# Two of the value slabs of a fused encoder block: bf16 copies written in the second pass over the rows instead of the first

## The chip, the cores and the metric

The kernel runs on the 8 cores of one Trainium2 chip. Each core works on 2 of the 16 sequences with the whole set of weights, and no data passes between cores. The metric is the device time of the slowest core in microseconds (us); the median of several runs is given.

## The reference

Input and output are 16 sequences of 2048 positions with 1024 channels, fp32. What matters here is the second half of the layer, the gated MLP:

```python
h = rms_norm(x, norm2_g)
gate, val = split(h @ ffn_w_up, 2)            # 1024 -> 2 x 3072
gate = causal_dwconv(gate, conv_w, conv_b)    # width 3
x = x + (gelu(gate) * val) @ ffn_w_down       # 3072 -> 1024
```

Before it stands a token mixer: a combined projection (lru_x, lru_gate, q, k, v), a recurrent unit on one half of the channels, differential attention on the other, and an output projection. A final RMSNorm ends the layer.

## The kernel before, in words

**Work and order.** A core's 4096 positions are cut into 8 groups of 512. TensorE's dense work is a list of units (`units`), laid out window by window by `window(f)` (line 1223): for group f the output projection, 12 gate units, the next group's lru_x and lru_gate, 8 value units, 12 more gate units, 16 more value units, the q (and later k and v) units of group f+2, then five of the eight down-projection units; the other three stand in the next window. Each dense unit is 8 matmuls of 512 columns (24 for a down unit). Attention of group f+1 is woven in between at a pace measured in units.

**Weights.** They don't fit in SBUF. They are cut into slabs: 19 slabs `a` of 128 x 4096 (5 for the input projection, 2 for the output projection, 6 for the gate half, numbers 7 to 12, and 6 for the value half, numbers 13 to 18) and 8 slabs `d` of 128 x 3072 for the down projection. A slab `a` serves four units. Slabs pass through a ring of three slots (`ring`), so the load of a slab goes out when the slab three places before it has been used up.

**First pass and later passes.** The weights come as fp32 in DRAM (`wa`, `wd`) and are used as bf16. In the first pass (`n in fresh` in `loader`, line 1290) SP loads a slab `a` as fp32 in two halves of 1 MB into one of two staging buffers (`stage_load`, line 648; the buffers are slots of `xp`), POOL casts each half into the ring (L1313), and SP stores the bf16 slab to a scratch tensor in DRAM (`wa16`, named `sa_d` in the code; the profile calls it `wa`, too). In all later passes SP loads the bf16 slab, 1 MB, from there. Slabs `d` go another way: the first use loads them by a casting DMA on POOL's queue straight from fp32 into the ring, and `store_down` (line 1344) stores them from the ring to `wd16`. In the trace all loads of a slab, from either source, have the line L133 and are called `ring<-wa` or `ring<-wd`; the staging loads are `xp<-wa`, the stores `wa<-ring` and `wd<-ring`.

**The planner.** No order is left to the hardware: `Flow.run` is a list scheduler in Python that keeps an estimate of when each engine is free and each result is ready, and always emits the operation that could start earliest. Each engine then executes its instructions in that order and waits on semaphores. DMAs are planned in `Sched.dma` (line 118): SP's queue is one serial wire at 300e3 bytes per us, POOL's one at 220e3, they delay one another where they overlap, and a transfer lands 4 us after its end on the wire. A POOL cast of 2048 columns is planned at 2.23 us. A DMA instruction occupies its queue's engine until its semaphores are met, so what stands behind it on SP or POOL waits as well.

**Fillers.** Where the planner expects TensorE to wait for over 0.7 us (over 2.2 us from 330 us of its own clock on), `fill` (line 237) emits matmuls of a constant tile (`ones` by `ones`, L1447) for 85% of the expected gap, to keep the engine busy. They are real instructions with a fixed number.

**Other lines named below.** L765 is a dense unit's matmuls (projection, gate, value), L789 those of a down unit, L1111 attention scores, L1145 attention's second product, L1133 the exponential on ScalarE. L609 and L617 are squares and their sums for the norms; L968 and L977 copy the gate convolution's two halo columns on POOL; L970 moves a gate unit from PSUM on ScalarE; L957 is the last product of the recurrent unit on POOL.

Of the kernel before, what the change touches and what calls it, by code (L numbers as in the profile page):

```python
# [305 lines left out]
def o_act(cols, fn, reads, writes, tset=None):  # L306
    return ("op", "act", t_act(cols), fn, reads, writes, tset, 0.1)
# [6 lines left out]
def o_pool(cols, fn, reads, writes, two=True, dur=None):  # L314
    return ("op", "pool", t_pool(cols, two) if dur is None else dur, fn, reads, writes, None, 0.05)
# [82 lines left out]
def build(nseq, S, pk_off, npar, st_off, nst):  # L398
# [6 lines left out]
    wa_d = nc.dram_tensor("wa", [19, 128, 4096], F32, kind="ExternalInput").ap()  # L405
# [4 lines left out]
    sa_d = nc.dram_tensor("wa16", [19, 128, 4096], BF16).ap()  # L410
# [3 lines left out]
    with ExitStack() as st:  # L414
# [4 lines left out]
        ring = T("ring", [128, NRING, 4096], BF16)  # L419
# [55 lines left out]
        b_ring = nb("ring", NRING)  # L475
        b_sa = nb("sa", 19)
# [27 lines left out]
        SL_IN, SL_OUT, SL_UP = 0, 5, 7  # L504
# [60 lines left out]
        P_T, P_SMALL, P_EV, P_D, P_BG = 0, 1, 2, 3, 5  # L565
# [188 lines left out]
        def rv(r):  # L754
            if r < NRING:
                return ring[:, r, :]
            return aT[:, HOME[r]:HOME[r] + 8, :].rearrange("p a b -> p (a b)")

        def b_rv(r):
            return [b_ring[r]] if r < NRING else b_aT[HOME[r]:HOME[r] + 8]  # L760
# [526 lines left out]
        pre_ring = {}  # L1287
        PRE_RING = {0: (0, None), 1: (2, None), 2: (1, None), 3: (3, None), 4: (3, 3), 5: (4, None), 6: (3, 4)}

        def loader():  # L1290
            for n, (kind, i) in enumerate(slabs):
                if n in PRE_RING:
                    r, behind = PRE_RING[n]
                    if behind is not None:
                        yield need(("slab_end", behind))
                else:
                    r = yield get("ring")
                if n in fresh:
                    for half in range(2):
                        yield need(("st", i, half))  # L1300
                        sb = staged[(i, half)]
                        dst = rv(r)[:, half * 2048:half * 2048 + 2048]
                        if isinstance(sb, list):
                            src, b_src = tL[:, sb[0]:sb[0] + 4, 0:G], b_L[sb[0]:sb[0] + 4]
                            dst = dst.rearrange("p (a b) -> p a b", a=4)
                        else:
                            src = xp[:, 4 + 2 * sb:6 + 2 * sb, :, :].rearrange("p a b c -> p (a b c)")
                            b_src = b_x[4 + 2 * sb] + b_x[5 + 2 * sb]
                        if n == 0 and half == 1:
                            yield o_act(2048, lambda e, dst=dst, src=src: e.activation(out=dst, in_=src, func=AF.Copy),  # L1310
                                        b_src, b_rv(r))
                        else:
                            yield o_pool(2048, lambda e, dst=dst, src=src: e.tensor_copy(out=dst, in_=src), b_src,  # L1313
                                         b_rv(r), two=False)
                        if isinstance(sb, list):
                            for s_ in sb:
                                yield put("L", s_)
                        else:
                            yield put("st", sb)
                    if n == max(fresh):  # L1320
                        yield mark(("st_free",))
                    ring_of[n] = r
                    yield mark(("slab", n))
                    pre_ring[i] = r
                    if n not in (0, 1, 2, 4):
                        yield ("dma", "sp", sa_d[i], rv(r)[:, 0:4096], b_rv(r), [b_sa[i]], 1 << 20)
                    continue
                if kind == "a":
                    yield ("dma", "sp", ring[:, r, :], sa_d[i], [b_sa[i]], [b_ring[r]], 1 << 20)
                elif b_sd[i].w is None:  # L1330
                    yield ("dma", "pool", ring[:, r, 0:3072], wd_d[i], [], [b_ring[r]], 3 << 19,
                           {"max_dma_last_dim": 4096})
                    yield ("go", store_down(i, r), P_D)
                else:
                    yield ("dma", "sp", ring[:, r, 0:3072], sd_d[i], [b_sd[i]], [b_ring[r]], 3 << 18)
                ring_of[n] = r
                yield mark(("slab", n))

        def give_back(n, r):
            yield need(("stored", slabs[n][1]))  # L1340
            if r < NRING:
                yield put("ring", r)

        def store_down(i, r):
            yield ("dma", "sp", sd_d[i], ring[:, r, 0:3072], [b_ring[r]], [b_sd[i]], 3 << 18)
# [5 lines left out]
        def dense():  # L1351
            for i, (kind, g, k) in enumerate(units):
# [52 lines left out]
                if slab_end[n] == i:  # L1405
                    yield mark(("slab_end", n))
                    if n in PRE_RING and r < NRING:
                        yield ("go", give_back(n, r), P_D)
                    elif r < NRING:
                        yield put("ring", r)  # L1410
# [49 lines left out]
        fl.go(setup(), P_SMALL)  # L1460
        fl.go(opening(), P_D)
        fl.go(loader(), P_D)
        fl.go(dense(), P_D)
        for g in range(ngrp):
# [25 lines left out]
def layout(inputs, nseq, S, ncores):  # L1490
    pk, stp = pack_params(inputs)
    params = pk.build()
    stage = stp.build()
    key = (nseq, S)
    if key not in _CACHE:
        _CACHE[key] = build(nseq, S, pk.off, pk.n, stp.off, stp.n)[0]
    nc = _CACHE[key]
    f32 = lambda a: np.asarray(a, np.float32)
    x = f32(inputs["x"])
    w_in, w_out = f32(inputs["w_in"][0]), f32(inputs["w_out"][0])  # L1500
    w_up, w_dn = f32(inputs["ffn_w_up"][0]), f32(inputs["ffn_w_down"][0])
    cols = [w_in[:, i * 512:(i + 1) * 512] for i in range(5)] + [w_out[:, i * 512:(i + 1) * 512] for i in range(2)]
    cols += [w_up[:, i * 512:(i + 1) * 512] for i in range(12)]
    wa = np.ascontiguousarray(np.stack([slab_of(c) for c in cols]))
    wd = np.ascontiguousarray(np.stack([slab_of(w_dn[:, i * 128:(i + 1) * 128]) for i in range(8)]))
    in_maps = []
    for c in range(ncores):
        xs = x[c * nseq:(c + 1) * nseq].reshape(nseq * S // G, G, 8, 128).transpose(0, 3, 2, 1)
        in_maps.append({"x": np.ascontiguousarray(xs), "wa": wa, "wd": wd, "params": params, "stage": stage})
    return nc, in_maps  # L1510
# [15 lines left out]
```

How the kernel before makes its waits and increments, by code:

```python
            def body(e):  # L154
                for fn, waits, sem, inc in self.prog[k]:
                    for s, v in waits:
                        e.wait_ge(self.sems[s], v)
                    if fn is not None:
                        ins = fn(e)
                        ins.then_inc(self.sems[sem], inc)
```

## Time and profile before

| | |
|---|---|
| median of 3 runs | 1855.85 us (1855.73 to 1857.02) |
| the profiled execution | 1858.44 us |
| its span on the slowest core | 1856.9 us (cores: 1851.3 to 1856.9) |
| TensorE busy | 1755.5 us, 95% |
| VectorE, ScalarE, POOL busy | 1113.0, 1064.1, 524.8 us |
| DMA moved | 306.52 MB, mean 165 GB/s |

All times in the sections below are microseconds from the start of the span of that one execution, on its slowest core. The span is the time from the first to the last instruction. A busy engine is one that executes an instruction; for TensorE that takes in the fillers. A bracket behind a row of a timeline names how long the engine had been idle before it and what released it.

### The profile page before, as it was taken

How to read it: one execution, taken by the hardware profiler on the slowest of the kernel's cores; microseconds unless marked ns; L12 is line 12 of the kernel's file. 1: busy time of each engine (PE TensorE's matmuls, PEld its weight loads, DVE VectorE, ACT ScalarE, POOL GpSimd, SP SyncE). 2: the span in 40 equal slices, each digit the busy share in tenths (PEclk: the TensorE clock that was granted, in tenths of full speed). 3: DMA queues.
4: the chain of work that ended last, by engine and by line, in shares of the span. 5: the costliest groups of instructions: out<-in, count | busy, mean ns of one | idle time of the engine just before them, and what ended most of it. 6: DMA issues, size and time to landing. Idle time of an engine off the chain costs nothing.

```text
span 1856.9 us, 33265 instructions; the slowest of 8 cores (1851.3 to 1856.9 us)
## 1 busy us (share of the span) xinstructions
PE 1755.5 (95%) x9943; PEld 910.1 (49%) x10130; DVE 1113.0 (60%) x2162; ACT 1064.1 (57%) x1832; POOL 524.8 (28%) x694
## 2 busy tenths in 40 slices
PE   9888989999899999999999999999989999899998
PEld 6445445554455544544444544555445554454445
DVE  3875887257851487536882488615884157753653
ACT  4574566447864578734573466635685457842641
POOL 2443343133511244113610334112441122203210
PEclk9999999999999999999999999999999999999999
DMA  9885587976343253434625354432624334244543
GB/s 290 261 236 172 176 270 247 217 180 196 123 156 129 103 199 120 154 133 143 230 95 179 137 182 159 153 131 103 227 104 158 114 109 155 90 159 159 182 142 131
DMA packets 56142, 306.52 MB, mean 165 GB/s; under 512 B 5792, under 2 KB 7968, under 8 KB 32288
## 3 DMA queue, kind: packets, MB, share of 16 engines
q1 hardware_dynamic: 52768, 298.10, 47.9%
q0 software_dynamic: 3200, 6.29, 2.3%
q8 instruction: 86, 1.41, 0.3%
q14 instruction: 88, 0.72, 0.1%
HBM read 266.62 MB, written 44.04 MB: 167 GB/s over the span
## 4 chain that ended last, share of the span: by engine, by line
PE 82%; issue 6%; DVE 5%; ACT 3%; DMA 3%; POOL 1%; DVEq 0%; SPq 0%; ACTq 0%; POOLq 0%
PE pb L765 38%; PE pb L789 18%; PE pb L781 6%; PE pb L1111 6%; PE pb L1145 6%; PE pb L1377 2%; PE pb L773 2%; PE pb L1447 2%; DMA ring<-wd 1%; PE pb L588 1%; ACT PT L1133 1%; DMA tG<-stage 1%; DVE H L626 1%; ACT tG L974 1%; PE pb L914 1%
## 5 line engine op out<-in xcount | busy, mean ns | idle before, releaser
L765 PE MATMUL pb<-H,ring 128*128 128x512 bf16 x3686 | 857.4, 381 | 34.4 <-ACT tG L974 14.3
L765 PEld LDWEIGHTS pb<-H,ring 128*128 128x128 bf16 x3784 | 361.2, 98 | 452.8 <-issue 56.6
L1133 ACT ACTIVATE PT<-pb 128x512 bf16<-128x512 f32 (+3 forms) x640 | 314.7, 532 | 289.8 <-PE pb L1111 125.2
L789 PE MATMUL pb<-aT,ring 128*128 128x512 bf16 (+1 forms) x1568 | 347.2, 369 | 3.4 <-DMA ring<-wd 1.4
L617 POOL TENSOR_TENSOR tN<-tN 128x512 f32<-128x512 f32 x147 | 192.8, 1312 | 534.8 <-ACT tN L608 523.4
L1004 DVE TENSOR_TENSOR xp<-pb,xp 128x512 f32<-128x512 f32 x125 | 86.2, 690 | 302.2 <-PE pb L789 228.1
L789 PEld LDWEIGHTS pb<-aT,ring 128*128 128x128 bf16 x1608 | 153.2, 98 | 154.8 <-issue 4.7
L1111 PE MATMUL pb<-qz,KT 128*128 128x512 bf16 (+3 forms) x627 | 185.0, 348 | 23.3 <-ACT PT L1133 19.1
L608 ACT ACTIVATE tN<-xp 128x512 f32<-128x512 f32 x162 | 101.3, 629 | 179.4 <-DVE xp L1004 156.8
L1145 PE MATMUL pb<-Va,PT 128*128 128x129 bf16 x2176 | 187.6, 220 | 14.4 <-DVE tO L1181 9.4
L991 DVE TENSOR_TENSOR aT<-pb,aT 128x512 bf16<-128x512 f32 x192 | 130.9, 686 | 115.4 <-PE pb L765 106.5
L1145 PEld LDWEIGHTS pb<-Va,PT 128*128 128x128 bf16 x2176 | 152.2, 98 | 79.7 <-issue 18.0
L1130 DVE TENSOR_TENSOR pb<-pb,prm 128x256 f32<-128x256 f32 (+1 forms) x304 | 105.5, 376 | 125.8 <-PE pb L1111 118.8
L981 DVE SCALAR_TENSOR_TENSOR tG<-tG,prm 128x512 f32<-128x512 f32 x192 | 149.5, 785 | 29.7 <-ACT tG L974 28.4
L981 DVE SCALAR_TENSOR_TENSOR aT<-tG,prm 128x512 bf16<-128x512 f32 x192 | 156.1, 818 | 10.7 <-DVE tG L966 0.9
L974 ACT ACTIVATE tG<-pb,prm 128x512 f32<-128x512 f32 x192 | 149.0, 783 | 10.0 <-DVE aT L981 4.9
L977 POOL COPY fhalo<-tG 128x2 f32<-128x2 f32 x192 | 73.6, 385 | 271.1 <-ACT tG L970 266.2
L970 ACT ACTIVATE tG<-pb 128x512 f32<-128x512 f32 x192 | 115.8, 604 | 57.5 <-PE pb L765 30.1
L1111 PEld LDWEIGHTS pb<-qz,KT 128*128 128x128 bf16 x640 | 62.4, 98 | 102.3 <-issue 38.8
L626 DVE SCALAR_TENSOR_TENSOR H<-xp,prm,tN 128x512 bf16<-128x512 f32 x120 | 90.0, 813 | 19.7 <-ACT tN L601 19.7
L781 PE MATMUL pb<-mixT,ring 128*128 128x512 bf16 x434 | 101.0, 379 | 0.7
L917 ACT ACTIVATE tL<-pb,sm 128x512 f32<-128x512 f32 x64 | 43.7, 686 | 88.5 <-PE pb L914 77.2
(107 smaller groups left out, 1647.6 us busy)
## 6 DMA issues: line engine op xcount, KB each, us to landing
ring<-wa SPq DMA_DIRECT2D x128, 1024.0 KB, 4.9
ring<-wd SPq DMA_DIRECT2D x56, 768.0 KB, 4.2
xp<-wa SPq DMA_DIRECT2D x36, 1024.0 KB, 8.5
xp<-x SPq DMA_DIRECT2D x64, 512.0 KB, 8.8
wa<-ring SPq DMA_DIRECT2D x15, 1024.0 KB, 10.6
out<-xp SPq DMA_DIRECT2D x28, 512.0 KB, 6.9
ring<-wd POOLq DMA_DIRECT2D x8, 768.0 KB, 11.5
wd<-ring SPq DMA_DIRECT2D x8, 768.0 KB, 8.3
```

The lines of the kernel that those rows point to most:

```text
L617: fn = lambda e: e.tensor_tensor(out=tN[:, acc, :], in0=tN[:, acc, :], in1=tN[:, sq, :], op=ALU.add)
L626: yield o_dve(G, lambda e, d=d, src=src: e.scalar_tensor_tensor(out=hd[0][:, d, :], in0=src, scalar=pv(gname, d, d + 1), in1=tN[:, rb, :], ...
L765: last = e.matmul(banks[bank][:], lhsT=rv(r)[:, kk * 512 + c * 128:kk * 512 + (c + 1) * 128], rhs=hd[0][:, kk, :], start=(kk == 0), stop=( ...
L781: last = e.matmul(banks[bank][:], lhsT=rv(r)[:, kk * 512 + c * 128:kk * 512 + (c + 1) * 128], rhs=mixT[:, kk, :], start=(kk == 0), stop=(k ...
L789: last = e.matmul(banks[bank][:, 0:hi - lo], lhsT=rv(r)[:, kk * 128:(kk + 1) * 128], rhs=aT[:, kk, lo:hi], start=(kk == 0), stop=(kk == 23))
L970: yield o_act(G, lambda e: e.activation(out=tG[:, gb, 2:514], in_=banks[bank][:], func=AF.Copy), [b_ps[bank]], [b_G[gb]])
L974: yield o_act(G, lambda e: e.activation(out=tG[:, ga, 0:G], in_=banks[bank][:], func=AF.Identity, scale=w(2), bias=pv("fcb", fc, fc + 1)), ...
L981: yield o_dve(G, lambda e, j=j, dst=dst: e.scalar_tensor_tensor(out=dst, in0=tG[:, gb, j:j + G], scalar=w(j), in1=tG[:, ga, 0:G], op0=ALU. ...
L991: yield o_dve(G, lambda e: e.tensor_tensor(out=aT[:, fc, :], in0=banks[bank][:], in1=aT[:, fc, :], op=ALU.mult), [b_ps[bank], b_aT[fc]], [ ...
L1111: yield o_pe(t_pe(N), lambda e, bank=bank, N=N, slot=slot, h=h, jj=jj, c=c, i0=i0: e.matmul(banks[bank][:, 0:N], lhsT=KT[:, slot, h, jj * ...
L1133: yield o_act(N, lambda e: e.activation(out=PT[:, p, 0:N], in_=banks[bank][:, 0:N], func=AF.Exp), [b_ps[bank]], [b_PT[p]], "exp")
L1145: last = e.matmul(banks[ab][:, off:off + 129], lhsT=PT[:, p, (il - i0) * 128:(il - i0 + 1) * 128], rhs=Va[:, slot * 4 + j % 4, h, 0:129], ...
```

## The change

The two value slabs with the numbers 15 and 18 (the third and the sixth of the six) are no longer stored to `wa16` in the first pass. In the second pass, where the loader finds that such a slab has no bf16 copy, it loads it by a casting DMA on POOL's queue from the fp32 weights into the ring (2 MB read, 1 MB written), and starts a new chain `store_late` that stores the slab from the ring to `wa16` on SP's queue once it has landed. From the third pass on both slabs are loaded as the others are. The planner is told 2 MB at POOL's rate for the load.

```diff
+        LATE = (SL_UP + 8, SL_UP + 11)
+
         def loader():
...
-                    if n not in (0, 1, 2, 4):
+                    if n not in (0, 1, 2, 4) and i not in LATE:
                         yield ("dma", "sp", sa_d[i], rv(r)[:, 0:4096], b_rv(r), [b_sa[i]], 1 << 20)
                     continue
-                if kind == "a":
+                if kind == "a" and b_sa[i].w is None:
+                    yield ("dma", "pool", ring[:, r, :], wa_d[i], [], [b_ring[r]], 1 << 21, {"max_dma_last_dim": 4096})
+                    yield ("go", store_late(i, r), P_D)
+                elif kind == "a":
                     yield ("dma", "sp", ring[:, r, :], sa_d[i], [b_sa[i]], [b_ring[r]], 1 << 20)
...
+        def store_late(i, r):
+            yield ("dma", "sp", sa_d[i], ring[:, r, :], [b_ring[r]], [b_sa[i]], 1 << 20)
```

## Rows read from the trace of the kernel before

**Rows 1.** The page's head: span, then busy time and instructions of TensorE.

```profile
span 1856.9 us, 33265 instructions; the slowest of 8 cores (1851.3 to 1856.9 us)
...
PE 1755.5 (95%) x9943; PEld 910.1 (49%) x10130; DVE 1113.0 (60%) x2162; ACT 1064.1 (57%) x1832; POOL 524.8 (28%) x694
```

**Rows 2.** Busy time by stretch: stretch, length, engines, clock, DMA share, GB/s.

```profile
262.00:343.00 81.00, 71.41 (x441) 41.17 (x449) 55.64 (x115) 47.57 (x84) 26.94 (x22) 0.98 0.84 237
478.00:501.00 23.00, 20.26 (x122) 10.52 (x123) 19.36 (x33) 20.97 (x41) 10.05 (x23) 1.00 0.26 93
513.00:533.00 20.00, 19.69 (x133) 10.65 (x135) 12.66 (x24) 16.99 (x32) 2.47 (x3) 1.00 0.30 107
```

**Rows 3.** The same for the fillers of L1447 alone (TensorE, then weight loads).

```profile
262.00:343.00 81.00, 10.63 (x74) 10.20 (x74) 0.98 0.84 237
```

**Rows 4.** Timeline of TensorE, first pass: start, duration, what.

```profile
300.86 1.33 PE L1447 MATMUL pb<-ones 128*128 128x128 f32 x10
...
311.70 1.11 PE L1447 MATMUL pb<-ones 128*128 128x128 f32 x8
...
333.64 1.89 PE L789 MATMUL pb<-aT,ring 128*128 128x512 bf16 x8 [1.37 <-DMA ring<-wd]
...
339.98 0.89 PE L1447 MATMUL pb<-ones 128*128 128x128 f32 x6
...
341.41 1.05 PE L1447 MATMUL pb<-ones 128*128 128x128 f32 x8
```

**Rows 5.** Timeline of SP's queue, first pass, issues.

```profile
273.14 0.43 SPq L133 DMA_DIRECT2D wa<-ring  x1
281.56 2.62 SPq L133 DMA_DIRECT2D xp<-wa  x2
...
309.01 0.33 SPq L133 DMA_DIRECT2D wa<-ring  x1
...
310.45 4.23 SPq L133 DMA_DIRECT2D xp<-x  x4
```

**Rows 6.** Timeline of POOL, first pass: last casts of slabs five and six, second down load.

```profile
291.62 1.89 POOL L1313 CAST ring<-xp 128x2048 bf16<-128x2048 f32 x1 [0.60 <-DMA xp<-wa]
...
307.04 1.89 POOL L1313 CAST ring<-xp 128x2048 bf16<-128x2048 f32 x1
...
321.99 0.78 POOL L133 DMA_DIRECT2D ring<-wd  x1 [8.02 <-PE pb L1111]
```

**Rows 7.** The chain that ended last, in order of time: the first down slab.

```profile
313.04 20.35 DMA ring<-wd
```

**Rows 8.** Casting loads on POOL: the one of 321.99; all eight, issue (ns) and landing.

```profile
ring<-wd POOLq DMA_DIRECT2D x1, 768.0 KB, 17.2
...
L133 POOL DMA_DIRECT2D ring<-wd x8: 772/778/925, 313.0 to 390.5; - x8
...
DMA to landing us min/median/max: 7.4/11.5/20.4
```

**Rows 9.** Timeline of SP's queue, second pass, four of the slab loads.

```profile
478.31 0.32 SPq L133 DMA_DIRECT2D ring<-wa  x1
...
500.75 0.32 SPq L133 DMA_DIRECT2D ring<-wa  x1
...
512.39 0.32 SPq L133 DMA_DIRECT2D ring<-wa  x1
...
532.65 0.32 SPq L133 DMA_DIRECT2D ring<-wa  x1
```

**Rows 10.** Timeline of POOL, second pass.

```profile
476.42 1.26 POOL L617 TENSOR_TENSOR tN<-tN 128x512 f32<-128x512 f32 x1
...
478.23 1.72 POOL L617 TENSOR_TENSOR tN<-tN 128x512 f32<-128x512 f32 x1
...
517.12 1.16 POOL L957 TENSOR_TENSOR mixT<-gg,tL 128x512 bf16<-128x512 bf16 x1 [15.01 <-DVE tL L946]
```

**Rows 11.** Timeline of ScalarE, second pass.

```profile
482.09 0.60 ACT L970 ACTIVATE tG<-pb 128x512 f32<-128x512 f32 x1 [1.13 <-POOL tG L968]
```

## The prediction, made before the change was run

> **What bounds the kernel now.** I read the page's head first. The profiled execution took 1858.44 us around a span of 1856.9 us, of which TensorE is busy 1755.5 us [rows 1]. What is left to win is the 101 us in which it waits, and the matmuls that do no work. Next I asked for the stretch in which the two stores leave, from 262 us (sixth gate slab, then val slabs three to six, the q slab, the first down-projection slabs) to 343 us. TensorE is busy 71.41 of 81 us there and the DMA engines 0.84 of the time [rows 2]. But 10.63 us of that busy time are the ones-by-ones fillers [rows 3]: matmuls that the planner writes into the program where it expects TensorE to have nothing to do. The stretch therefore has 9.59 us of idle time and 10.63 us of fillers, 20.2 us that compute nothing.
>
> The timeline shows where the fillers stand [rows 4]: ten (1.33 us) right ahead of the fifth val slab, eight (1.11 us) ahead of the sixth, six and eight (0.89 and 1.05 us) ahead of the second down slab. They are fixed in the program, so they cost their time even if the chip has the data already. It has: the second cast of slab five ended at 291.62 + 1.89 = 293.5 us and TensorE began its fillers at 300.86; the second cast of slab six ended at 308.9, the fillers began at 311.70 [rows 4, 6]. So the planner's own DMA model is slower than the chip here, and **what a removed store is worth is decided by what it does to the plan, not to the wire**. One place is a real wait: the first down slab, issued at 313.04, takes 20.35 us to land and stands on the chain that ended last [rows 7]; TensorE waited 1.37 us for it [rows 4].
>
> **The change, part by part.** Slabs are still loaded as fp32 and cast in the first pass; only the two stores move.
>
> *Third slab's store leaves the first pass.* It is issued at 273.14, behind the loads of slab four and ahead of those of slab five at 281.56 [rows 5]. On the chip those loads wait for staging space, not for the store, so nothing is won there directly. In the plan SP's wire is one serial resource: two halves and a store are 3 x 3.5 = 10.5 us a slab by the constants in the code, while the two staging buffers alone (3.5 on the wire, 4.0 to land, 0.15, a cast of 2.23) allow a slab every 9.9 us. The store's absence therefore advances the later loads by between 0.6 and 3.5 us in the plan. Fillers ahead of slabs five and six that can go: 1.33 + 1.11 = 2.44 us at most, nothing at least. I take half, **1.2 us**, since the lower of the two plan figures is the one that the staging buffers allow in a steady cycle.
>
> *Sixth slab's store leaves.* SP held it until 309.01, when its cast was done; behind it stand the q reload and the four loads of x [rows 5]. The first down slab then shares the wire with all of them. One transfer of 1 MB fewer at the 237 GB/s of the stretch [rows 2] is about 4 us of wire. The 1.37 us wait goes (I take **1.4**; at least 0). In the plan the x loads and the second down slab (issued 321.99, landed after 17.2 us, at 339.2 [rows 6, 8]) come up to 3.5 us earlier, more than the 1.94 us of fillers ahead of it; I take **1.9**, between 0 and 1.94. The slab had landed when those fillers began, so they are pure cost today. What is late next: TensorE's waits for the softmax tiles and for VectorE, which remain.
>
> *Second pass, two SP loads become casting loads on POOL.* The nearest rows are the eight casting loads of the down weights: 0.78 us of POOL each, landing after 7.4, 11.5 and 20.4 us (minimum, median, maximum) for 768 KB [rows 8]. A slab here has 4096 columns against 3072, so by 4/3: 1.04 us of POOL, landing in 9.9, 15.3 or 27.2 us (estimates from these rows). The cover: a load is issued when the slab three before it has ended, so the issue times on SP also mark the slabs. The third slab's load goes at 478.31 and it is first used when slab five's load goes, at 500.75: 22.4 us of cover. The sixth's goes at 512.39 and it is used at 532.65: 20.3 us [rows 9]. The median, with 1.04 us of issue, fits under both with 6.0 and 3.9 us to spare. So I cost the landing at nothing; without the cover it would be 15.3 us each.
>
> POOL executes in order, and at 478 us it is busy end to end with sums of squares and halo copies [rows 10]. A load that waits there for TensorE and then issues for 1.04 us holds up the halo copies, and ScalarE already waited 1.13 us for one of these at 482.09 [rows 11]. TensorE may see between 0 and 1.0 us of it; I take **0.5**. At 512 us POOL has 2.47 us of work in 20 [rows 2]; nothing there.
>
> *Two late stores on SP.* The third slab's store waits for the landing, near 478.3 + 1 + 15.3 = 494.6; if it stands ahead of the fourth slab's load, that load goes some 4 us later and still has until 512.39 [rows 9]: nothing. The extra reads fall where the DMA engines are 0.26 to 0.30 busy [rows 2]: nothing. The slot itself is refilled three slabs later, over 10 us behind the store: nothing.
>
> **Sum:** 1.2 + 1.4 + 1.9 - 0.5 = 4.0 us less. Against the profiled execution's 1858.44 that is 1854.4; the median of the runs shown lies 2.6 us below that execution, so the forecast for the median is 1855.85 - 4.0 = **1851.9 us**. The bounds of the terms alone run from 5.7 us won to 1.0 us lost. A measurement of this kernel can tell about 0.2%, 3.7 us, from no change; the forecast lies just past that.
>
> **The rivals.**
>
> *Hidden anyway.* The plan is held by the staging buffers, the fillers stay or turn into idle time ahead of VectorE and ScalarE, and only the 1.4 us wait goes, less the 0.5 on POOL: 1855.85 - 0.9 = 1855. For it: TensorE's other waits in the stretch end on VectorE and ScalarE, not on DMA. Against: the fillers stand right ahead of new slabs.
>
> *The casting load is late.* The point is a landing over 22.4 us for the third slab or 20.3 for the sixth, counted from the free slot. At the worst landing, 27.2, TensorE waits 4.8 + 6.9 = 11.7 us, less the 4.0 won: 1855.85 + 7.7 = 1863.6. A smaller form needs no slow wire: if the sixth load stands on POOL behind the mixing product that waited until 517.12 [rows 10], it issues near 518.3 and lands at 518.3 + 1.0 + 15.3 = 534.6, 2 us late. Against: the 20.35 us landing came beside six other transfers, and this stretch has little traffic.
>
> *POOL kept from issuing by VectorE.* Between 478 and 501 us VectorE is busy 19.36 of 23 us [rows 2], by the code mostly with the gate convolution's taps and the norm's scaling, which read two operands from SBUF. If such work held the casting load's issue until it let up near 501, the slab would land near 501 + 1 + 15.3 = 517, 16.5 us late, and the kernel would take 1855.85 + 16.5 - 4.0 = 1868. Against it: in that same stretch a POOL sum took 1.72 us against 1.26 for the one before [rows 10], a delay of half a microsecond, not a stop. The Trainium skill ("SBUF — State Buffer", the box on VectorE blocking software-generated DMA) says that POOL cannot write descriptors while VectorE holds the port pair that they share, and advises issuing from another queue; this speaks against the change. The rows agree with a slowing, not with a blockade.
>
> **How the numbers follow.** Chances: the forecast 0.46 (its own range 1846 to 1852.1), hidden anyway 0.38 (1852.1 to 1859), the late load 0.11, the blocked issue 0.05. The low end takes half of the 20.2 us that compute nothing in the stretch, since everything that the planner places behind it may be ordered anew: 1855.85 - 10 = 1846. The high end takes a late load of some 7 us less the gain: 1859. Outside lie most of the late load, the blocked issue and a few hundredths below 1846, together under 0.2. Faster by over 0.2%: 0.46; within 0.2%: 0.38; slower: 0.16.
>
> **What would show it.** Right: no stores of the third and sixth slab ahead of 310 us; the q reload before 309; fewer than the 10.63 us of fillers of now between 262 and 343 us; no wait of TensorE for the first down slab; two more POOL loads near 474 and 508 us landing in 10 to 16 us; no wait of TensorE on them. The window that ends with the last q unit should close 1 to 3 us earlier, and the lead should hold to the end. Wrong: the fillers unchanged (hidden anyway), a TensorE wait that ends on a load from the fp32 weights (late), a POOL issue of many microseconds (blocked), or a lead at 343 us that is gone by 560 us, which would be a loss in the second pass that I have put at half a microsecond.

## The result, and the profile after

The changed kernel takes 0.9945 of the time of the one before, with a 95% interval of 0.9925 to 0.9964: 10.2 us less, between 6.7 and 13.9. Three of its five runs were slowed by a lower clock on one die or both, so their plain median (1994.35 us) says nothing; the other two took 1846.94 and 1845.64 us, and the ratio comes from those. The forecast was 1851.9 us, 4.0 us less: right in direction, and under half of the size.

The page of the profiled execution (1846.94 us) reads as follows: head, parts 1 and 5.

```profile
span 1845.1 us, 33422 instructions; the slowest of 8 cores (1838.8 to 1845.1 us)
...
PE 1765.5 (96%) x10112; PEld 909.8 (49%) x10112; DVE 1109.8 (60%) x2162; ACT 1064.6 (58%) x1832; POOL 528.2 (29%) x696
...
L789 PE MATMUL pb<-aT,ring 128*128 128x512 bf16 (+1 forms) x1608 | 352.9, 369 | 0.0
```

The slowest core is core 5 here and was core 0 before, so the comparisons below set a core against the same core. That matters for the 101 us of [rows 1], too: core 0's trace before lacks matmul records (9943 for 10130 weight loads), and what they would fill counts as idle there. On core 5, whose trace has all 10130, TensorE was busy 1771.7 of 1855.8 us before, and its span less its busy time went from 84 to 80 us; the other 6 us are busy time. POOL issued two instructions more (694 before), the two casting loads. TensorE no longer waits for a down slab (last column of L789; on core 5 it was 0.2 us before).

**The first pass** shows the signs that the forecast named. SP's queue on core 5 (start, duration, what), first before, then after. The store of 307.00 is slab six's, that of 294.06 slab five's; after, no store stands between it and the q reload.

```profile
307.00 0.33 SPq L133 DMA_DIRECT2D wa<-ring  x1
307.52 0.32 SPq L133 DMA_DIRECT2D ring<-wa  x1
307.93 3.01 SPq L133 DMA_DIRECT2D xp<-x  x4
```

```profile
294.06 0.36 SPq L133 DMA_DIRECT2D wa<-ring  x1
298.39 0.33 SPq L133 DMA_DIRECT2D ring<-wa  x1
302.26 5.88 SPq L133 DMA_DIRECT2D xp<-x  x4
```

The sixth slab's store held this queue until 307.00, and x was loaded from 307.93 (309.01 and 310.45 on core 0, [rows 5]); now the q reload goes 9.1 us earlier and x is loaded from 302.26. TensorE at the second down slab, first in the kernel before, core 5, then after, the same core:

```profile
334.59 1.89 PE L789 MATMUL pb<-aT,ring 128*128 128x512 bf16 x8
336.31 0.59 PE L1111 MATMUL pb<-qz,KT 128*128 128x512 bf16 x2
336.75 0.22 PE L1145 MATMUL pb<-Va,PT 128*128 128x129 bf16 x1
336.80 0.89 PE L1447 MATMUL pb<-ones 128*128 128x128 f32 x6
337.53 0.86 PE L1111 MATMUL pb<-qz,KT 128*128 128x512 bf16 x2
338.24 1.05 PE L1447 MATMUL pb<-ones 128*128 128x128 f32 x8
339.12 0.38 PE L1111 MATMUL pb<-qz,KT 128*128 128x512 bf16 x1
339.34 1.89 PE L789 MATMUL pb<-aT,ring 128*128 128x512 bf16 x8
```

```profile
334.29 1.89 PE L789 MATMUL pb<-aT,ring 128*128 128x512 bf16 x8
336.02 0.59 PE L1111 MATMUL pb<-qz,KT 128*128 128x512 bf16 x2
336.45 1.89 PE L789 MATMUL pb<-aT,ring 128*128 128x512 bf16 x8
```

From the last eight matmuls of the first down slab to the first eight of the second it was 339.34 - 334.59 = 4.75 us and is 2.16: 2.6 us less. The fourteen fillers are gone, and so are three of the five score matmuls that stood there (they come later). Over the stretch, the fillers of core 5 went from 9.53 us to 6.96, from 74 to 46 (the windows view for their line alone, before and after). In the program 18 are gone: these fourteen, and four of the ten ahead of the fifth slab. The other ten stood at 261.93 before and now end ahead of 262.

```profile
262.00:343.00 81.00, 9.53 (x74) 8.91 (x74) 0.98 0.93 255
```

```profile
262.00:343.00 81.00, 6.96 (x46) 6.83 (x46) 0.98 0.82 226
```

**The second pass** holds the larger part. Its two casting loads on POOL (core 5), with the busy times of the stretch around the second (TensorE, weight loads, VectorE, ScalarE, POOL, clock, DMA share, GB/s), the landing of each in us, and SP's load of the slab two places behind the third one, which goes out when that slab is first used:

```profile
477.01 0.81 POOL L133 DMA_DIRECT2D ring<-wa  x1
...
500.68 0.74 POOL L133 DMA_DIRECT2D ring<-wa  x1 [7.67 <-PE pb L765]
```

```profile
500.00:502.00 2.00, 2.00 (x11) 0.94 (x10) 2.00 (x5) 2.00 (x2) 0.74 (x1) 1.00 0.00 0
```

```profile
ring<-wa POOLq DMA_DIRECT2D x1, 1024.0 KB, 9.8
...
ring<-wa POOLq DMA_DIRECT2D x1, 1024.0 KB, 9.0
```

```profile
491.08 17.04 SPq L133 DMA_DIRECT2D ring<-wa  x2
```

They land at 486.8 and 509.7, and TensorE waits for neither. The cover was shorter than the prediction read it, 14.1 us for the third slab (491.08 - 477.01) and 19.1 for the sixth (used at 519.74): the first load stood on POOL behind sums of squares and halo copies. It was issued 6.2 us after the start of the matmuls that follow on the freed slab (470.8); before, SP issued it 0.3 us after these (475.12 and 474.8). What changed for TensorE is the order around the window's last batch of gelu. Core 5 before: VectorE, ScalarE, TensorE.

```profile
495.19 5.38 DVE L626 SCALAR_TENSOR_TENSOR H<-xp,prm,tN 128x512 bf16<-128x512 f32 x8
...
502.25 1.45 ACT L974 ACTIVATE tG<-pb,prm 128x512 f32<-128x512 f32 x2 [1.79 <-DVE sm L1165]
503.72 1.28 ACT L855 ACT_TABLE_LOAD   x1
...
503.18 3.61 PE L765 MATMUL pb<-H,ring 128*128 128x512 bf16 x16 [1.91 <-ACT tG L974]
508.23 0.84 PE L1145 MATMUL pb<-Va,PT 128*128 128x129 bf16 x12 [1.45 <-DVE tO L1181]
```

Core 5 after:

```profile
504.79 5.39 DVE L626 SCALAR_TENSOR_TENSOR H<-xp,prm,tN 128x512 bf16<-128x512 f32 x8
...
495.93 1.28 ACT L855 ACT_TABLE_LOAD   x1
...
496.51 8.80 PE L765 MATMUL pb<-H,ring 128*128 128x512 bf16 x40
505.15 0.84 PE L1145 MATMUL pb<-Va,PT 128*128 128x129 bf16 x12
```

L626 is the scaling that ends the input norm of the fourth group, first read by the q units at the window's end. Before, these eight instructions stood on VectorE ahead of the last taps of the gate convolution. ScalarE's L974, which writes the tile that the taps work on, waited 1.79 us for VectorE, and the batch of gelu stands behind it (its table load was at 503.72). TensorE waited twice for what VectorE had pushed back: 1.91 us for L974 and 1.45 us for L1181, a step of attention's output that VectorE does between those taps. After, the same eight stand behind the batch, which starts 7.8 us earlier (4.0 of them are the lead that this core already had at 471 us), and TensorE runs 40 matmuls on end. From 470 to 560 us TensorE's waits on core 5 add up to 5.9 us before and 1.8 after.

The leads by segment say how much each place is worth. I number the dense matmuls (projection, gate, value, down) of a core in the order of execution, from 0 on, and take the start of the same one in both traces: the 880th (334.59 us on core 5 before, 334.29 after), the 1360th (471.15 and 467.15) and the 1760th (590.55 and 580.46). The lead is the difference; a segment's lead is what is gained inside it. On cores 1, 3, 5 and 7 every trace holds all of these matmuls, in one order; some of the others lack records. The table holds the experiments below, too; a star marks a core whose granted clock fell between 460 and 520 us in that run. In the trace before it fell on cores 1 and 5 of the four.

```
us gained            fillers  880 to 1360    1360 to 1760: cores
                              (all four)       1      3      5      7
changed kernel         582    3.70 to 3.73   5.92   4.40   6.09   4.41
third only             596    0.00           1.51   0.00   0.00* -1.64*
sixth only             586    3.70 to 3.73   5.92   4.41   6.08   4.40
first pass only        582    3.70 to 3.72   5.92   4.40   6.10   4.39
second pass only       600    0.00           1.52  -1.69*  0.05* -1.57*
norm behind batch      600    0.00           4.19*  2.46*  4.25*  2.47*
norm ahead again       582    3.48 to 3.72   3.13  -0.06*  1.63*  1.63
store behind reload    586    2.50 to 2.53   1.51  -1.51*  1.68  -1.69*
norm behind, all       552    3.70 to 3.72   5.91   4.40   6.10   4.40
no fillers there       568    0.00           1.52  -1.68*  0.00*  0.00
both, no fillers       496    3.70 to 3.72   5.93   4.40   6.09   4.41
```

The clock is read from the windows view (its column ahead of the DMA share). Core 5 before, with TensorE's timeline at that place, and then both for the same place on core 3 before:

```profile
480.00:482.00 2.00, 1.76 (x9) 0.81 (x10) 1.18 (x3) 2.00 (x5) 0.70 (x6) 0.73 0.00 0
482.00:484.00 2.00, 2.00 (x6) 0.68 (x5) 0.66 (x1) 1.94 (x4) 0.37 (x3) 0.50 0.00 0
```

```profile
480.24 0.38 PE L1111 MATMUL pb<-qz,KT 128*128 128x512 bf16 x1 [1.72 <-ACT PT L1133]
...
480.80 3.49 PE L765 MATMUL pb<-H,ring 128*128 128x512 bf16 x8
```

```profile
482.00:484.00 2.00, 2.00 (x17) 1.21 (x16) 1.60 (x4) 2.00 (x5) 0.52 (x3) 1.00 0.00 0
```

```profile
480.41 0.38 PE L1111 MATMUL pb<-qz,KT 128*128 128x512 bf16 x1 [1.75 <-ACT PT L1133]
...
480.94 1.89 PE L765 MATMUL pb<-H,ring 128*128 128x512 bf16 x8
```

Both cores had the same two waits for a softmax tile, 0.32 and some 1.7 us. On core 5 the clock then stood at half (1.2 GHz) and eight matmuls took 3.49 us; on core 3 it stayed at 2.4 GHz and they took 1.89. The fall costs 1.6 us, which is the step between the starred and the other cells of the table. With that known the rows become plain: at an equal clock the changed kernel gains 4.4 us in this segment, and on cores where the clock had fallen before and doesn't now, 1.5 to 1.7 us more.

### The profile page after: what moved, and what is told of

It reads as the page before. It is cut to its first block, busy times and chain, and to the rows that moved or that the text cites. A ratio compares the mean times of both kernels' runs of the same rounds, so it can differ in the third digit from the quotient of the medians.

```text
span 1845.1 us, 33422 instructions; the slowest of 8 cores (1838.8 to 1845.1 us)
## 1 busy us (share of the span) xinstructions
PE 1765.5 (96%) x10112; PEld 909.8 (49%) x10112; DVE 1109.8 (60%) x2162; ACT 1064.6 (58%) x1832; POOL 528.2 (29%) x696
## 4 chain that ended last, share of the span: by engine, by line
PE 85%; DVE 5%; issue 5%; ACT 4%; DMA 1%; POOL 1%; DVEq 0%; ACTq 0%; SPq 0%; POOLq 0%
PE pb L765 40%; PE pb L789 18%; PE pb L1111 6%; PE pb L781 6%; PE pb L1145 6%; PE pb L1455 3%; PE pb L1385 2%; PE pb L773 2%; DMA tG<-stage 1%; PE pb L588 1%; ACT PT L1133 1%; ACT tG L974 1%; DVE H L626 1%; PE pb L914 1%; DVE tL L887 1%
## 5 line engine op out<-in xcount | busy, mean ns | idle before, releaser
L765 PE MATMUL pb<-H,ring 128*128 128x512 bf16 x3784 | 868.7, 381 | 26.8 <-ACT tG L974 12.8
L789 PE MATMUL pb<-aT,ring 128*128 128x512 bf16 (+1 forms) x1608 | 352.9, 369 | 0.0
L789 PEld LDWEIGHTS pb<-aT,ring 128*128 128x128 bf16 x1608 | 153.4, 98 | 153.3 <-issue 2.9
L1111 PE MATMUL pb<-qz,KT 128*128 128x512 bf16 (+3 forms) x640 | 188.8, 348 | 19.9 <-ACT PT L1133 15.3
L974 ACT ACTIVATE tG<-pb,prm 128x512 f32<-128x512 f32 x192 | 149.1, 782 | 7.7 <-DVE aT L981 4.4
L626 DVE SCALAR_TENSOR_TENSOR H<-xp,prm,tN 128x512 bf16<-128x512 f32 x120 | 88.0, 797 | 21.2 <-ACT tN L601 20.1
```

Of the source, the lines that this page charges most:

```text
L626: yield o_dve(G, lambda e, d=d, src=src: e.scalar_tensor_tensor(out=hd[0][:, d, :], in0=src, scalar=pv(gname, d, d + 1), in1=tN[:, rb, :], ...
L765: last = e.matmul(banks[bank][:], lhsT=rv(r)[:, kk * 512 + c * 128:kk * 512 + (c + 1) * 128], rhs=hd[0][:, kk, :], start=(kk == 0), stop=( ...
L789: last = e.matmul(banks[bank][:, 0:hi - lo], lhsT=rv(r)[:, kk * 128:(kk + 1) * 128], rhs=aT[:, kk, lo:hi], start=(kk == 0), stop=(kk == 23))
L974: yield o_act(G, lambda e: e.activation(out=tG[:, ga, 0:G], in_=banks[bank][:], func=AF.Identity, scale=w(2), bias=pv("fcb", fc, fc + 1)), ...
L1111: yield o_pe(t_pe(N), lambda e, bank=bank, N=N, slot=slot, h=h, jj=jj, c=c, i0=i0: e.matmul(banks[bank][:, 0:N], lhsT=KT[:, slot, h, jj * ...
```

## The experiments

Each was run beside the kernel before on the same chip; ratios are to that kernel, with a 95% interval. `...` in an edit marks lines left out.

**Third slab only.** From the changed kernel:

```diff
-        LATE = (SL_UP + 8, SL_UP + 11)
+        LATE = (SL_UP + 8,)
```

> Only the third value slab is stored late; the sixth keeps its store in the first pass. Theory A (the gain is the sixth slab's store alone: it leaves SP's queue and the DMA wire ahead of the first down slab; the second window's gain follows from it by a new order of instructions): within 1 us of the kernel before, ratio 0.9995 +- 0.0010, lead at the end of the second window under 1 us. Theory B (each late slab brings its share): about half of the 10 us, ratio 0.997. Theory C (the casting loads of the second pass themselves loosen something there): some 2 to 3 us, all of it in the second window.

Measured: 0.9984 [0.9958, 1.0011]; four fillers fewer (596 for 600), nothing gained from the 880th matmul to the 1360th, and behind it only the difference of the clock. Those fillers stood ahead of the 768th, before the table begins. There the step from the 767th matmul to the 768th went from 2.44 us to 1.99 on all four cores; by the 848th 0.1 to 0.2 us of it were left. The third slab's store was all but free.

**Sixth slab only.** `LATE = (SL_UP + 11,)`.

> Only the sixth value slab is stored late; the third keeps its store in the first pass. Theory A: nearly the whole gain, 9 to 10.5 us, ratio 0.9945 to 0.995, with about 4 us of it by the end of the first window and 5 in the second. Theory B: about half, ratio 0.997. Theory C: 4 us of the first window and half of the second window's 5, ratio 0.9965.

Measured: 0.9947 [0.9927, 0.9966], and the same leads as the whole change, cell by cell. All of the gain behind the 880th matmul is the sixth slab's.

**First pass only.** In the kernel before; neither slab is stored, and later passes load the neighbouring slab's copy in its place, so their traffic is that of the kernel before.

```diff
...
-                    if n not in (0, 1, 2, 4):
+                    if n not in (0, 1, 2, 4) and i not in LATE:
...
                 if kind == "a":
+                    i = i - 1 if i in LATE else i
```

> The first-pass half of the change alone: neither of the two slabs is stored at all, and all later passes load the neighbouring slab's bf16 copy in their place by SP as before, so the products with these two slabs use other weights from the second pass on; no casting loads, no late stores. Theory A: the whole gain, 9 to 11 us, ratio 0.9945, including the 5 us in the second window, though nothing changes there but the order. Theory C: only the first window's 4 us, ratio 0.998.

Measured: 0.9929 [0.9896, 0.9961], and again the same leads. The gain is made by what leaves the first pass, in the second window too, where this kernel has neither casting loads nor late stores.

**Second pass only.** In the kernel before; both stores stay, and the first reload of the two slabs is a casting load.

```diff
...
+                if kind == "a" and i in LATE and i not in recast:
+                    recast.add(i)
+                    yield ("dma", "pool", ring[:, r, :], wa_d[i], [], [b_ring[r]], 1 << 21, {"max_dma_last_dim": 4096})
-                if kind == "a":
+                elif kind == "a":
```

> The second-pass half alone: both slabs are stored in the first pass as before, and in the second pass they are loaded by the casting transfers on POOL's queue instead of by SP; no late stores. Theory A: no difference, ratio 1.000 +- 0.0010 (it would show a cost of up to 1 us if POOL's extra issues held up the halo copies). Theory C: 5 us faster in the second window, ratio 0.997.

Measured: 0.9990 [0.9967, 1.0012]. On core 5, where the clock fell in both kernels, the second segment differs by 0.05 us; the other three cells are the clock's 1.5 to 1.7. The casting loads cost nothing and win nothing.

**Norm behind the batch, in the kernel before.** No store moves. The exponential of the fourth group's norm, and with it the scalings, wait in the plan for the window's last batch of gelu (the chain of this norm is `rstd_of`; "gelu" is marked where the batch is issued).

```diff
...
             yield put("bank", bk)
+            if hold is not None:
+                yield need(hold)
...
-            rb = yield from rstd_tail(st_["acc"])
+            rb = yield from rstd_tail(st_["acc"], ("gelu", g - 2, 5) if g == 3 else None)
```

> The kernel before, with all stores where they were, and one order changed in the second window: the input norm of the fourth group (its exponential on ScalarE and with it the eight scalings on VectorE) is held back until the window's last GELU batch is through. If the second window's 5 us come from that order alone: first window unchanged, 4 to 6 us won in the second, ratio 0.997. If they come from something that the removed stores do to the DMA traffic: no change, ratio 1.000.

Measured: 0.9977 [0.9968, 0.9986], 4.3 us less (2.6 to 5.9). In its trace (core 5) the batch comes at 497.97, and the scalings behind it:

```profile
497.97 1.28 ACT L857 ACT_TABLE_LOAD   x1
...
507.99 4.72 DVE L628 SCALAR_TENSOR_TENSOR H<-xp,prm,tN 128x512 bf16<-128x512 f32 x7
```

Its clock fell on all four cores of the table. On cores 1 and 5, where it had fallen before as well, the gain is 4.2 us; on 3 and 7 it is 2.5, and 2.5 + 1.6 = 4.1. So this one order, with every store where it was, gives nearly all of the 4.4 us.

**Norm ahead again, in the changed kernel.** The opposite: the last batch waits in the plan until the fourth group's norm is scaled.

```diff
                 yield need(("batch", f))
+                if f == 1:
+                    yield need(("h1", 3))
```

> The changed kernel with that order undone: the second window's last GELU batch waits until the norm's eight scalings of the fourth group are emitted. If the order is the cause: the first window's 4 us stay, of the second's 5 us some 3 to 5 are lost again, ratio to the kernel before 0.9965 to 0.998. If it is not: as the changed kernel, 0.9945.

Measured: 0.9965 [0.9953, 0.9977]. The first segment keeps its 3.7 us, and the second falls from 4.4 to 1.6 (core 7, with no fall of the clock in either kernel). Core 5 shows how: VectorE's last tap, the scalings ahead of the batch, TensorE's wait behind them, and then the clock.

```profile
497.15 0.75 DVE L983 SCALAR_TENSOR_TENSOR aT<-tG,prm 128x512 bf16<-128x512 f32 x1
...
498.42 5.38 DVE L626 SCALAR_TENSOR_TENSOR H<-xp,prm,tN 128x512 bf16<-128x512 f32 x8
...
504.80 5.30 PE L765 MATMUL pb<-H,ring 128*128 128x512 bf16 x16 [3.00 <-DVE aT L993]
```

```profile
506.00:508.00 2.00, 2.00 (x6) 0.64 (x5) 1.09 (x3) 0.43 (x2) 0.00 (x0) 0.50 1.12 210
```

Taking the order away costs 2.8 us, giving it wins 4.2. The two needn't be equal: here the scalings stand ahead of the batch but behind the last tap, which is not the order of the kernel before.

**Store behind the reload.** In the kernel before, the sixth slab's store is still made in the first pass, but SP issues it behind the q reload instead of ahead of it.

```diff
...
+                    if i == SL_UP + 11:
+                        behind_q.append((i, r))
-                    if n not in (0, 1, 2, 4):
+                    elif n not in (0, 1, 2, 4):
...
+                    for i_, r_ in behind_q:
+                        yield ("dma", "sp", sa_d[i_], ring[:, r_, :], [b_ring[r_]], [b_sa[i_]], 1 << 20)
+                    behind_q.clear()
```

> The kernel before, with the sixth slab's store kept in the first pass but issued on SP behind the reload of the q slab, not ahead of it. It tells the order on SP's queue from the bytes on the wire. If the place in the queue makes the first window's gain: 2 to 4 us won, ratio 0.998 to 0.9985, the fillers ahead of the second down slab gone, the norm's order in the second window as before, and so none of the second window's 5 us. If the bytes make it: ratio 1.000.

Measured: 0.9984 [0.9974, 0.9993], 3.0 us less; 2.5 us in the first segment, all of it at the second down slab, the same fourteen fillers gone; nothing in the second. In its trace the reload goes at 294.61 and the store at 303.56:

```profile
294.61 0.33 SPq L133 DMA_DIRECT2D ring<-wa  x1
303.56 0.32 SPq L133 DMA_DIRECT2D wa<-ring  x1
303.98 2.91 SPq L133 DMA_DIRECT2D xp<-x  x4
```

Of the 3.7 us, then, 2.5 belong to the place of the store in SP's order and 1.2 to its being absent; most of these 1.2 are won in the sixteen matmuls behind that spot (by the 904th the changed kernel has 3.4 us and this one 2.4). The place alone gives no better order in the second window; the store's absence does.

**Norm behind the batch in every window**, in the changed kernel: the edit above with `g >= 3`.

> The changed kernel, with the input norm held back behind the last GELU batch in all windows from the second on (groups four to eight), not only where the changed plan happens to do so. If the order is the cause and holds in the other windows too: another 5 to 11 us, ratio to the kernel before 0.989 to 0.992. If the second window is special: as the changed kernel, 0.9945.

Measured: 0.9916 [0.9903, 0.9929], 15.6 us less; four runs from 1841.82 to 1842.87 us. The leads up to the 1760th matmul are those of the changed kernel, and 4.7 to 6.7 us more come behind it, where the changed kernel stands between 1.6 us lost and 0.2 won. The interval touches that of the changed kernel (0.9925 to 0.9964); the traces tell the two apart.

**No fillers there.** In the kernel before, the planner writes no filler while its clock for TensorE is between 270 and 320 us.

```diff
+        if 270 < free < 320:
+            return
```

> The kernel before, with no fillers where the planner's own clock stands between 270 and 320 us: those ahead of the fifth and sixth value slab and of the second down slab are left out (4.4 us of matmuls in the trace of before), all else is as before. If they were pure cost on the chip, because the data was there already, 3 to 4.4 us are won in the first window and nothing in the second, ratio 0.998. If the chip waits for the data anyway: idle time takes their place, ratio 1.000.

Measured: 0.9987 [0.9952, 1.0022], 32 fillers fewer, and nothing gained. Around the eighteen ahead of the fifth and sixth slab (760th to 848th matmul) it is 0.0 and 0.1 us lost on cores 3 and 5, and 1.3 and 1.4 on cores 1 and 7, where the clock fell there. At the second down slab of core 3 the fourteen are gone and the time isn't:

```profile
335.99 1.89 PE L791 MATMUL pb<-aT,ring 128*128 128x512 bf16 x8
337.71 0.59 PE L1113 MATMUL pb<-qz,KT 128*128 128x512 bf16 x2
338.14 0.22 PE L1147 MATMUL pb<-Va,PT 128*128 128x129 bf16 x1
338.93 0.86 PE L1113 MATMUL pb<-qz,KT 128*128 128x512 bf16 x2 [0.57 <-ACT PT L1135]
340.42 0.38 PE L1113 MATMUL pb<-qz,KT 128*128 128x512 bf16 x1 [0.63 <-ACT PT L1135]
340.64 1.89 PE L791 MATMUL pb<-aT,ring 128*128 128x512 bf16 x8
```

340.64 - 335.99 = 4.65 us, against 4.75 with fillers on the same core. The score matmuls that the plan has put ahead of the slab wait for the exponential (L1135) to free their banks. The fillers covered that wait; the order of the score matmuls is what costs.

**Both: norm behind every batch, and no fillers** (from 240 to 320 us of the planner's clock), in the changed kernel.

> The changed kernel with the norm held back in all windows and without the fillers between 240 and 320 us of the planner's clock (7.3 us of matmuls in the changed kernel's trace). If both causes are right and independent: the 0.9916 of the held norm and a further 2 to 6 us, ratio to the kernel before 0.9885 to 0.9905. If the fillers' places turn into waits: 0.9916.

Measured: 0.9886 [0.9811, 0.9961], too wide to be told from the run with fillers (0.9916); its leads in the two segments are the same to 0.02 us.

## Why the prediction was right or wrong

**What bounds the kernel: right in the main.** The stores changed the time where the matmuls came in another order: the sixth's by its place in SP's order and by its absence, the third's hardly. The wait for the first down slab alone is one of the chip and not of the plan. The sizes read from [rows 1] and [rows 2] were too large, since core 0's trace lacks matmul records: the 101 us that TensorE waits are 84 on core 5, and the 9.59 us idle from 262 to 343 (441 matmuls for 449 weight loads) are 5.7 there.

**Third slab, 1.2 us: wrong, 0.1 to 0.2.** Four fillers of ten went ahead of the fifth slab and none ahead of the sixth; the 0.45 us that this saved there were mostly given back ahead of the sixth, and nothing of it shows behind the 880th matmul.

**First down slab, 1.4 us: the wait went, but the size is that of one core.** It was 1.37 us on core 0, 0.19 on core 5 and 0.64 in the mean of the eight. In the seven kernels in which the sixth slab's store doesn't stand ahead of the reload, TensorE waits for this slab on no core of any trace; in the five in which it does, it waits 0.2 to 1.7 us on 14 of 40. The store behind the reload is enough for that.

**Second down slab, 1.9 us: right place, wrong reason.** It gave 2.6 us at that spot and 3.7 by the 1360th matmul. But "pure cost today" fell with the run without fillers: they filled waits for the exponential. What ended was an order, in which the plan had pulled score matmuls forward to bridge a late slab.

The three terms of the first pass add up to 4.5 us, and from the 760th matmul to the 1360th the four cores gained 4.1 to 5.4. That this fits is luck: one term was 1 us too large, another 1.8 too small.

**Casting loads, -0.5 us and no wait: 0.5 too much.** They landed in 9.8 and 9.0 us, at the lower end of the estimate (9.9 to 27.2) or under it. With covers of 14.1 and 19.1 us, that left 4.3 and 10.0; at the estimate's median of 15.3 the third slab would have been late. What held the first load up was POOL's own work ahead of it, not the other way round, and no copy was delayed so that TensorE saw it: the second-pass-only kernel differs by 0.05 us. The two late stores cost nothing, as forecast; the first-pass-only kernel has none and the same leads. The rivals of a late load and of a blocked one fell with this, and "hidden anyway" fell with the fillers that went. The second load was issued in 0.74 us while VectorE was busy for the whole of 500 to 502 us. The Trainium skill ("SBUF — State Buffer", the box on VectorE blocking software-generated DMA) says that POOL can't write descriptors while VectorE runs an operation that holds their shared ports; this trace shows no such stop with the VectorE work that stands here, and no run here tried other work.

**The step that failed** is the second pass as a whole: "TensorE may see between 0 and 1.0 us of it; I take 0.5". I priced there what the change adds, and put a new order of everything else at nothing. But the planner orders anew whatever comes behind a change, and without the sixth slab's store in the first pass it put one norm behind a batch of gelu instead of ahead. That was worth 4.4 us, and up to 1.7 us more through the clock. The text had this only as a remark on the low end ("everything that the planner places behind it may be ordered anew"), and that end, 1846, lies just above what was measured (1855.85 less 10.2 us). One sign of it stood in [rows 2], VectorE busy 19.36 of 23 us from 478 to 501. The 2.7 us that TensorE was idle there are other waits; the two that went, 1.91 and 1.45 us, stood between 501 and 513 on core 0, outside of both second-pass stretches of [rows 2].

**The sum, afterwards:** 0.3 to 1.7 us from the 760th matmul to the 880th, 3.7 in the first segment, 4.4 in the second, and 0 to 1.7 of clock according to the core, is 9.3 to 10.3 us on the four cores, against 10.2 [6.7, 13.9] measured.

**Open:** why the store's absence tips the order of the norm, and moving it behind the reload doesn't (a matter of the planner's arithmetic, not of the chip).

## What to carry to other kernels

In a kernel whose order is laid out ahead by a scheduler, a small change early on is worth what the order behind it becomes: list, in the trace before, the places where work for later stands ahead of work on the path, since there the plan can tip either way, and fix them by hand if the better order is known (4.3 us for one window of the kernel before). Filler work isn't a cost until the trace shows what ends last when it is gone. And a transfer that waits for a late product, as the store for its cast here, holds back all that its queue has behind it: put it behind what doesn't wait.

## What the runs showed of the hardware that was not expected

In one execution, with the same waits of 0.32 and 1.7 us on TensorE, the granted clock fell to half on some cores and not on others, for 3.4 us and at a cost of 1.5 to 1.7 us each. In the six traces in which the 880th to 1760th matmul have the order of the kernel before or nearly so (before, third only, second pass only, norm behind batch, store behind reload, no fillers) it fell on 30 of 48 cores between 460 and 520 us; in the five with the changed kernel's order, on none of 40. The waits in that place are 0.32 and 1.30 us on core 3 of the changed kernel. With the norm ahead again it fell on 4 of 8 cores, not there but behind the wait of 3.00 us. What decides was not tried.
